# FFN down-projection: moving sums spread over the quads and three 26-product bodies, and a wait of GpSimd ahead of the first body's weight sums

**Profiler page.** How to read it: one execution, slowest core, us unless ns; L and a number is a source line. 1 busy time by engine, 2 the same in 40 slices (tenths; PEclk the granted TensorE clock), 3 DMA queues, 4 the chain that set the end, 5 groups by cost and what they waited for, 6 DMA issues and landing times.

```text
span 3227.0 us, 49995 instructions
## 1 busy us (share of the span) xinstructions
PE 3154.5 (98%) x16546; PEld 2528.4 (78%) x16546; DVE 2022.6 (63%) x4180; ACT 1026.7 (32%) x2255; POOL 1720.5 (53%) x1543
## 2 busy tenths in 40 slices
PE   8999999999999999999999999999999999999998
PEld 7787888767776888876546888878888688788886
DVE  6686767855555566786536555467677634476775
ACT  3533333013333233402317334123330334223310
POOL 4343887743221388784001433458878532378877
PEclk9999999999999999999999999999999999999999
DMA  3223223212111222221110111222232121222221
GB/s 135 84 85 125 79 85 105 80 46 72 53 54 39 105 79 90 101 98 46 66 52 21 66 58 59 82 82 86 99 106 78 54 71 66 79 76 88 99 105 53
DMA packets 68773, 250.64 MB, mean 78 GB/s; under 512 B 7569, under 2 KB 7569, under 8 KB 68545
## 3 DMA queue, kind: packets, MB, share of 16 engines
q1 hardware_dynamic: 68544, 247.72, 22.1%
HBM read 245.59 MB, written 2.10 MB: 77 GB/s over the span
## 4 chain that ended last, share of the span: by engine, by line
PE 88%; DVE 5%; ACT 3%; issue 2%; POOL 1%; DMA 0%; DVEq 0%; SPq 0%; ACTq 0%; POOLq 0%
PE psum L2694 38%; PE psum L2741 15%; PE psum L803 6%; PE psum L2631 5%; PE psum L2930 4%; PE psum L2222 3%; PE psum L1755 3%; PE psum L1782 2%; PE psum L2247 1%; PE psum L835 1%; PE psum L2942 1%; POOL scratch L3848 1%; PE psum L1809 1%; PE psum L873 1%; ACT scratch L1469 1%
## 5 line engine op out<-in xcount | busy, mean ns | idle before, releaser
L3848 POOL TENSOR_TENSOR scratch<-scratch 128x512 f32<-128x512 f32 (+1 forms) x616 | 679.5, 1113 | 163.6 <-DVE scratch L3504 57.8
L2694 PE MATMUL psum<-scratch 128*128 128x256 f32 (+2 forms) x3168 | 765.5, 382 | 0.7 <-DVE stream L3623 0.2
L2694 PEld LDWEIGHTS psum<-scratch 128*128 128x128 f32 x3168 | 599.3, 190 | 96.6 <-DVE stream L3623 5.8
L3553 DVE TENSOR_TENSOR scratch<-scratch,psum 128x256 f32<-128x256 f32 (+2 forms) x720 | 298.8, 422 | 204.3 <-PE psum L2694 183.7
L3521 DVE SCALAR_TENSOR_TENSOR psum<-scratch,params,psum 128x256 f32<-128x256 f32 (+2 forms) x704 | 312.6, 485 | 55.8 <-ACT psum L3118 55.8
L3138 ACT ACTIVATE scratch<-psum 128x256 f32<-128x256 f32 (+2 forms) x320 | 123.0, 386 | 384.8 <-PE psum L2694 380.8
L3623 DVE TENSOR_TENSOR stream<-stream,psum 128x256 f32<-128x256 f32 (+1 forms) x416 | 169.3, 419 | 113.5 <-PE psum L2694 110.5
L3848 POOL TENSOR_TENSOR scratch<-w_ring,scratch 128x512 f32<-128x512 f32 (+1 forms) x196 | 225.7, 1158 | 11.0
L2694 PE MATMUL psum<-acts,scratch 128*128 128x256 f32 (+2 forms) x832 | 216.2, 382 | 2.0 <-POOL scratch L3848 2.0
L3848 POOL TENSOR_TENSOR scratch<-w_ring 128x512 f32<-128x512 f32 x168 | 187.8, 1118 | 55.6 <-PE psum L2694 51.1
L2741 PE MATMUL psum<-scratch 128*128 128x256 f32 (+2 forms) x960 | 216.5, 381 | 0.6 <-ACT scratch L3159 0.4
(11 more groups left out here) (554 smaller groups left out, 6073.1 us busy)
## 6 DMA issues: line engine op xcount, KB each, us to landing
w_ring<-units SPq DMA_DIRECT2D x335, 512.0 KB, 3.5
scratch<-units SPq DMA_DIRECT2D x128, 512.0 KB, 4.2
residual<-x_t SPq DMA_DIRECT2D x4, 528.0 KB, 5.9
out_t<-residual SPq DMA_DIRECT2D x2, 512.0 KB, 3.5
out_t<-residual SPq DMA_DIRECT2D x1, 768.0 KB, 4.3
params<-cols SPq DMA_DIRECT2D x1, 568.5 KB, 10.1
out_t<-residual SPq DMA_DIRECT2D x1, 256.0 KB, 4.2
gate_w_sb<-gate_w SPq DMA_DIRECT2D x1, 96.0 KB, 10.0
```

The source lines that it names most:

```text
L2694: mm = nc.tensor.matmul(PS[:, bank, 0:H], weights(q), moving(q), start=(opens and q == 0), stop=(q == 1), skip_group_check=True)
L3553: v.tensor_tensor(row, row, PS[:, rank_bank(j, at), 0:H], ALU.add if sign > 0 else ALU.subtract).then_inc(r_later, 1)
L3848: g.tensor_tensor(blocks([RANK_BUFFERS + o for o, _, _ in sums]), blocks([a for _, a, _ in sums]), blocks([e for _, _, e in sums]), ALU.ad ...
```

**Starting point.**

- median of 3 runs: 3225.05 us (3224.82 to 3231.6)
- the profiled execution: its time, its span: 3228.9 us, 3227.0 us
- TensorE (PE) busy: 3154.5 us, 98%
- VectorE (DVE) busy: 2022.6 us, 63%
- GpSimd (POOL) busy: 1720.5 us, 53%
- ScalarE (ACT) busy: 1026.7 us, 32%
- mean granted TensorE clock: 0.996 of full speed
- chain that ended last: PE 88%, DVE 5%, ACT 3%, issue 2%, POOL 1%

**Reference program.**

```python
D_MODEL, SEQ, N_META, FFN_DIM = 1024, 512, 16, 2816   # all in float32
...
def conv_ffn(x, w_in, conv_w, conv_b, w_out):      # FFN 0 and 1; _conv_ffn, FFN 2 and 3, is alike
    h = causal_dwconv(x @ w_in, conv_w, conv_b)
    gate, val = h[..., :D_FF], h[..., D_FF:]
    return (jax.nn.gelu(gate) * val) @ w_out       # the down-projection: 528 or 512 tokens x 2816 times 2816 x 1024
```

**Change tried.** Moving sums of the down-projection, by where VectorE makes them (`(1, 12)` is sum 12 of the set for bodies 11 and 12, `(2, 0)` sum 0 of the set for 13 and 14; the key is the product after which it stands):

| | in the quads | body 11 | body 12 | body 13 | body 14 |
|---|---|---|---|---|---|
| before | 16 | 11 | 13 | 0 | 0 |
| after | 12 | 10 | 8 | 10 | 0 |

Besides, GpSimd begins the weight sums of body 11 only when moving sum 11, the twelfth, is there.

```diff
-DOWN_AT = ({1: (1, 16), 4: (1, 17), 7: (1, 18), 10: (1, 19), 12: (2, 0), 14: (2, 1), 16: (2, 2), 18: (2, 3), 20: (2, 4), 22: (2, 5), 24: (2, 6)},
-           {1: (2, 7), 3: (2, 8), 5: (2, 9), 7: (2, 10), 9: (2, 11), 11: (2, 12), 12: (2, 13), 14: (2, 14), 16: (2, 15), 18: (2, 16),
-            20: (2, 17), 22: (2, 18), 24: (2, 19)})
+DOWN_AT = ({1: (1, 12), 3: (1, 13), 6: (1, 14), 8: (1, 15), 11: (1, 16), 13: (1, 17), 15: (1, 18), 18: (1, 19), 20: (2, 0), 23: (2, 1)},
+           {1: (2, 2), 4: (2, 3), 7: (2, 4), 10: (2, 5), 13: (2, 6), 16: (2, 7), 19: (2, 8), 22: (2, 9)},
+           {1: (2, 10), 3: (2, 11), 5: (2, 12), 6: (2, 13), 8: (2, 14), 10: (2, 15), 12: (2, 16), 14: (2, 17), 16: (2, 18), 18: (2, 19)},
+           {})
...
-                    for q in {(0, "22"): (5,), (1, "11"): (6, 7, 8, 9), (1, "21"): (10, 11, 12, 13), (1, "22"): (14, 15)}.get((i, what), ()):
+                    for q in {(0, "22"): (5,), (1, "11"): (6, 7), (1, "21"): (8, 9), (1, "22"): (10, 11)}.get((i, what), ()):
                         rank_moving(q, 1)
...
-                            if part == 1 and at in DOWN_AT[i]:
-                                of, q = DOWN_AT[i][at]
+                            if at in DOWN_AT[2 * part - 2 + i]:
+                                of, q = DOWN_AT[2 * part - 2 + i][at]
                                 rank_moving(q, of)
...
                 if j == 1:
                     pool.wait_ge(r_moving, rank_moved(n, MOVED_FIRST - 1))
+                if j == RANK_UP + 1:
+                    pool.wait_ge(r_moving, rank_moved(n, 11, 1))
```

**Effect.** About level: a run takes 0.48% more time than it did.

The kernel after takes 3241.31 us (median of 9 runs, 3236.51 to 3248.53), the kernel before 3224.82 us (9 runs, 3221.86 to 3231.6). The ratio is 1.0048 with a 95% interval of 1.004 to 1.0056, that is 12.9 to 18.1 us slower. The profiled execution took 3238.38 us, its span 3236.6 us.

What follows compares the result with a forecast made beforehand. GpSimd's pace at the weight sums was taken to bound the bodies, with TensorE busy 98% of the span. Three FFNs at 3.5 us and FFN 0 at 2.5 made 13 us slower: 3238 us, 3226 to 3243 in 8 of 10 cases.

Steps and rivals of the forecast that it cites:

- GpSimd's pace bounds bodies 11 to 13: Bodies 11 to 13: TensorE's few stalls end at GpSimd's last weight sum; GpSimd took 24.4 us for body 12, 21.7 for 13.
- its 0.3 us for each: Bodies 12 and 13: each moving sum running beside GpSimd's weight sums costs it some 0.3 us; alone it needs about 20.5.
- The start 3.3 us later: Body 11, FFN 3: the wait makes GpSimd's third weight sum, and so product 18, come 3.3 us later.
- The ledger of the next two bodies: FFN 3: body 12's sums take 23.1 us, ending 2 us later; body 13's take 24, ending about 3184 against 3180.3.
- second term: Body 13: ten added moving sums make GpSimd's weight sums there take 24 us, against 21.7 us before.
- The sum: Whole kernel: three FFNs lose 3.5 us each and FFN 0 loses 2.5, making 13 us.
- The way to the other side: Bodies 11 and 12: thinner moving sums remove stalls, some 3 us per FFN, ending at 3214 us; chance of faster 0.12.

**Why the prediction was right.**

**The main cause.** The kernel became 15.5 us slower (12.9 to 18.1) because GpSimd starts the weight sums of the first 26-product body (body 11) only when the twelfth moving sum is there, 3.3 us later in effect, and doesn't catch up. The late start alone, with every moving sum where it had been, made the kernel 12.6 us slower (ratio 1.0039, 1.0027 to 1.0051); in the four stretches from the second quad to the end of the bodies it makes 10.7 of the 13.5 us lost. The new places of the moving sums alone left the time where it was (ratio 1.0008, 0.9997 to 1.0018).

**GpSimd's pace bounds bodies 11 to 13.** The prediction said that the stalls of TensorE end at GpSimd's last weight sum of a body. Product 18 of a body is the one that needs that sum. With the change it waits for GpSimd in three bodies instead of two (FFN 1 to 3). In FFN 3 TensorE needs 22.3 us from one product 18 to the next where nothing stalls it. GpSimd needs 20.9 us for its 18 sums with three moving sums beside them and 24.4 us with fourteen. (The forecast counted thirteen and about four in bodies 12 and 13 before; the trace has fourteen and five, with the same difference, so its 0.3 us for each stands.) An engine busy 53% of the span decides here, in a stretch where it is busy all the time.

**The start 3.3 us later.** This was read from the order of the work: two weight sums had been made while GpSimd would else have waited for a quad's product, and the wait threw that head start away. Product 18 of body 11 came 3.38 us later in the last FFN; 3.3 was forecast.

**The ledger of the next two bodies.** Five moving sums fewer in body 12 were to give back 1.5 us, and ten more in body 13 to make GpSimd's sums there take 24 us in place of 21.7. Product 18 of body 12 came 2.16 us later than before (forecast 2), that of body 13 3.81 us (forecast 3.6). The forecast doesn't quite add up in body 12: 24.4 us less 1.5 is 22.9, and it went on with 23.1; measured were 23.15, so the gain was 1.2 us and not 1.5. GpSimd's sums of body 13 took 23.73 us, and 20.90 us with the ten moving sums of that body left out: 0.31 us for each of the nine that ran beside them, where the forecast had 0.3. This second term is worth 5.7 us in the kernel's four FFNs (the four stretches fell from 458.16 to 452.42 us), but only behind a late start: without the wait, the 1.5 us by which product 18 of body 12 then comes earlier cover it.

**The sum.** The stretches from the second quad to the end of body 14 grew by 2.7, 3.4, 3.7 and 3.7 us, 13.5 in all; forecast were 2.5 in the first FFN and 3.5 in each of the others, 13 in all. The time forecast was 3238 us, measured were 3241.31. The rest of the kernel took between 2778 and 2785 us in the five profiled executions (span less the four stretches), without an order that would fit the edits, so the 2 us between 13.5 and the ratio's 15.5 are not explained, and lie within its interval.

**The way to the other side.** Faster by 11 us, had thinner moving sums let GpSimd catch up within body 11: they did not, since its 18 sums of body 11 took 22.51 us with seven moving sums beside them, and TensorE needs 22.3 us for a body. Thinner moving sums without the late start didn't make the kernel faster either: what body 12 won, body 13 lost.

**A rival that looked good in the list of waits.** By the list, TensorE's weight loads waited 18.3 us for VectorE's additions after, against 6.9 us before, as if the moving sums between the additions were the cause. With the late start alone, and no moving sum moved, the list has 14.7 us, and every one of these waits ended within 0.12 us of the weight sum that its product needed: they were waits for GpSimd under another name. So were 11.8 of the 18.3 us. With the moving sums spread and no late start, 8.8 of 9.7 us did end at an addition, and the kernel was not measurably slower (1.0008).

**What to carry to other kernels.**

Before making an engine wait at the start of a phase, look at what it does in the idle time that the profile shows there. Two weight sums made early were worth 2.5 to 2.8 us in each of the four FFNs, because GpSimd and TensorE run at nearly the same pace there and a lost head start isn't made up. Spreading VectorE's sums more thinly here only moved the contention from one body to the next; count it body by body against the pace of the engine that waits. And the engine that a list of waits names is an inference: compare when the wait ended with the end of each thing that the instruction needed, and bring in the suspected causes one at a time.

**What the runs showed of the hardware.**

VectorE's moving sums, whose operands lie in SBUF, and GpSimd's weight sums slow each other, while VectorE's additions, which read one operand from PSUM, keep their time. The instructions of the kernel after from 3116 to 3190 us, mostly bodies 11 to 13 of FFN 3, by line (duration in ns: least, median, most):

```profile
L3505 DVE TENSOR_TENSOR scratch<-acts x9: 855/1118/1635, 3126.3 to 3189.1; 128x512 f32<-128x512 f32 x9
L3505 DVE TENSOR_TENSOR scratch<-scratch x6: 684/908/1343, 3119.2 to 3185.8; 128x512 f32<-128x512 f32 x6
...
L3503 DVE SCALAR_TENSOR_TENSOR scratch<-acts x7: 684/1001/1802, 3138.7 to 3187.5; 128x512 f32<-128x512 f32 x7
...
L3624 DVE TENSOR_TENSOR stream<-stream,psum x69: 406/415/423, 3124.2 to 3188.8; 128x256 f32<-128x256 f32 x69
```

The timeline has GpSimd's longest weight sum of two blocks in this stretch, and one of the same size in body 14, where no moving sum runs:

```profile
3131.57 1.82 POOL L3851 TENSOR_TENSOR scratch<-scratch 128x512 f32<-128x512 f32 x1
...
3203.51 1.27 POOL L3851 TENSOR_TENSOR scratch<-w_ring 128x512 f32<-128x512 f32 x1
```

A moving sum takes 684 ns at least and up to 1802 ns, an addition 406 to 423 ns. For GpSimd a sum of two blocks, 1.27 us in body 14, took up to 1.82 us. The Trainium skill, page "SBUF — State Buffer", section "SBUF: two separate sides", says that VectorE and GpSimd share one pair of ports as "an **exclusive lock**, not a bandwidth split", which an instruction of VectorE with two SBUF inputs takes as well when GpSimd's reads SBUF, and that the other fully blocks. The durations agree with that in kind: a moving sum was held 1.12 us at most, less than one weight sum of 1.27 us, and a weight sum 0.55 us at most, less than one moving sum of 0.68 us. In size, the mean cost to GpSimd was 0.31 us for a moving sum that ran beside its sums, by the run that left ten of them out; the runs don't show how many of them a weight sum had to wait for.
